# Decay attention: the mask of diagonal blocks as a VectorE product on the probabilities in place of a TensorE product on the logits

### Which function is being tuned?

```python
logits = jnp.einsum('bhqd,bhkd->bhqk', qb, kh) * scale
logits = logits + cb[..., None] - c[:, :, None, :]      # cumulative log decay
mask = q_pos[:, None] >= k_pos[None, :]
logits = jnp.where(mask, logits, -jnp.inf)
p = jax.nn.softmax(logits, axis=-1)
return jnp.einsum('bhqk,bhkd->bhqd', p, vh)
```

### What was edited?

The matmul on the logits goes; the exponential is taken of the unmasked logits; VectorE multiplies the 128 by 128 diagonal part of the probabilities with a matrix of ones and zeros, in place, and `pv` of a diagonal block waits for that. The product of block n+1 (`dmask`) stands in the order right behind `pv` of block n, ahead of `orec`, `onorm`, the next `qk` and the filler of that chunk. The zeros and ones are made once from the matrix that was -30000 and 0.

```diff
+def on_diagonal(i):
+    qb, j = FOX_BLOCKS[i]
+    return j >= 4 * qb
...
 def order_fox(b):
     seq = [(h, i) for h in range(8) for i in range(len(FOX_BLOCKS))]
-    out = [[step for n in range(AHEAD) for step in (("qk", (b,) + seq[n]), ("exp", (b,) + seq[n]))]]
+    out = [[step for n in range(AHEAD) for step in (("qk", (b,) + seq[n]), ("exp", (b,) + seq[n]))]
+           + [("dmask", (b, 0, 0))]]
...
         chunk = [("pv", (b, h, i))]
+        if n + 1 < len(seq) and on_diagonal(seq[n + 1][1]):
+            chunk.append(("dmask", (b,) + seq[n + 1]))
...
                     m = nc.tensor.matmul(s[:, c0:512], lhsT=kq_tile(b, 0, h)[:, j * 128:(j + 1) * 128],
-                                         rhs=kq_tile(b, 1, h)[:, qb * 512 + c0:(qb + 1) * 512], start=True, stop=(r < 0))
-                    if r >= 0:
-                        e.wait_ge(s_ident, 2)
-                        m = nc.tensor.matmul(s[:, c0:c0 + 128], lhsT=ident_bf[:], rhs=mneg_bf[:], start=False, stop=True)
+                                         rhs=kq_tile(b, 1, h)[:, qb * 512 + c0:(qb + 1) * 512], start=True, stop=True)
                     m.then_inc(sem["qk"], 1)
                 elif kind == "pv":
...
-                    e.wait_ge(*at("exp", k))
+                    e.wait_ge(*at("dmask" if j >= 4 * qb else "exp", k))
...
-                    nc.vector.tensor_copy(out=mneg_bf[:], in_=mneg32).then_inc(s_ident, 1)
+                    nc.vector.tensor_scalar(out=keep_bf[:], in0=mneg32, scalar1=0.0, scalar2=1.0, op0=ALU.is_ge,
+                                            op1=ALU.mult).then_inc(s_ident, 1)
...
+                elif kind == "dmask":
+                    b, h, i = k
+                    qb, j = FOX_BLOCKS[i]
+                    c0 = (j - 4 * qb) * 128
+                    p = pbs[place[("exp", k)]][:, c0:c0 + 128]
+                    e.wait_ge(s_ident, 2)
+                    e.wait_ge(*at("exp", k))
+                    nc.vector.tensor_tensor(out=p, in0=p, in1=keep_bf[:], op=ALU.mult).then_inc(sem["dmask"], 1)
```

More of the change, by code:

```diff
@@ L672, in build_program @@
         ident_bf = sb("ident_bf", [128, 128], BF16)
-        mneg_bf = sb("mneg_bf", [128, 128], BF16)
+        keep_bf = sb("keep_bf", [128, 128], BF16)
         ones_bf = sb("ones_bf", [128, 128], BF16)
```

### What does the profiler show before the change?

How to read it: one execution, slowest core, us unless ns; L and a number is a source line. 1 busy time by engine, 2 the same in 40 slices (tenths; PEclk the granted TensorE clock), 3 DMA queues, 4 the chain that set the end, 5 groups by cost and what they waited for, 6 DMA issues and landing times.

```text
span 2955.0 us, 46050 instructions; the slowest of 8 cores (2943.6 to 2955.0 us)
## 1 busy us (share of the span) xinstructions
PE 2889.5 (98%) x15938; PEld 1405.5 (48%) x15938; DVE 1008.3 (34%) x1658; ACT 1278.6 (43%) x2194; POOL 209.8 (7%) x303
## 2 busy tenths in 40 slices
PE   5999999999999999999999999999999999999999
PEld 3555555444444444444445555554544444444444
DVE  3344444223343422122213444441334444221111
ACT  4677777233561432134116777751427514310110
POOL 1211000001000001000100000000000000000000
PEclk9999999999999999999999999999999999999999
DMA  8799502646323645565561312223552226434222
GB/s 176 88 122 126 59 14 32 73 65 80 37 34 43 198 116 139 165 187 137 135 108 22 48 25 33 34 43 42 84 64 29 51 50 210 131 119 159 96 81 104
DMA packets 273103, 262.88 MB, mean 89 GB/s; under 512 B 78410, under 2 KB 226032, under 8 KB 272880
## 3 DMA queue, kind: packets, MB, share of 16 engines
q0 software_dynamic: 169648, 153.65, 32.6%
q1 hardware_dynamic: 102304, 105.93, 13.6%
q10 hardware_dynamic: 928, 0.35, 0.1%
HBM read 293.99 MB, written 50.86 MB: 117 GB/s over the span
## 4 chain that ended last, share of the span: by engine, by line
PE 93%; DMA 2%; issue 2%; ACT 1%; DVE 1%; POOL 0%; DVEq 0%; ACTq 0%; POOLq 0%; SPq 0%
PE bank L988 75%; PE bank_tr L988 6%; PE bank L1064 4%; PE bank L1048 4%; PE bank L901 3%; DMA W<-w_in 1%; PE bank_tr L901 1%; DMA W<-w_fo 1%; PE bank L1052 0%; PE bank_tr L1015 0%; DMA W<-w_br_conv 0%; DMA VYC<-tmp 0%; DMA xt<-x 0%; ACT sq L1159 0%; ACT pb L1193 0%
## 5 line engine op out<-in xcount | busy, mean ns | idle before, releaser
L988 PE MATMUL bank<-R,W 128*128 128x512 bf16 x4440 | 1045.6, 379 | 5.4 <-ACT tmp L1233 4.1
L988 PEld LDWEIGHTS bank<-R,W 128*128 128x128 bf16 x4440 | 427.6, 98 | 490.2 <-issue 7.2
L1193 ACT ACTIVATE pb<-bank,bias_all,key_scale 128x512 bf16<-128x512 f32 (+3 forms) x640 | 440.1, 711 | 170.3 <-PE bank L1048 103.6
L988 PE MATMUL bank<-VYC,W 128*128 128x512 bf16 (+1 forms) x1600 | 363.0, 371 | 1.0 <-DMA W<-w_br_conv 0.8
L988 PE MATMUL bank<-R,VYC 128*128 128x512 bf16 x1472 | 328.2, 379 | 0.0
L1233 ACT ACTIVATE tmp<-bank 128x512 f32<-128x512 f32 x176 | 104.9, 597 | 471.6 <-PE bank L988 471.3
L1199 ACT ACTIVATE tmp<-bank 128x512 f32<-128x512 f32 x192 | 114.5, 597 | 440.1 <-PE bank L988 436.8
L1448 DVE TENSOR_TENSOR VYC<-bank,tmp 128x512 bf16<-128x512 f32 x176 | 121.7, 692 | 472.9 <-PE bank L988 398.7
L988 PEld LDWEIGHTS bank<-VYC,W 128*128 128x128 bf16 x1600 | 156.3, 98 | 178.3 <-issue 3.3
L1064 PE MATMUL bank<-VYC,pb 128*128 128x129 bf16 x2176 | 229.5, 221 | 6.8 <-DVE tmp L1358 4.4
L1064 PEld LDWEIGHTS bank<-VYC,pb 128*128 128x128 bf16 x2176 | 171.5, 98 | 133.7 <-issue 8.7
(11 more groups left out here) (136 smaller groups left out, 2542.1 us busy)
## 6 DMA issues: line engine op xcount, KB each, us to landing
W<-w_in POOLq DMA_DIRECT2D x62, 512.0 KB, 9.0
xt<-x SPq DMA_DIRECT2D x52, 512.0 KB, 6.2
Q<-out SPq DMA_DIRECT2D x64, 256.0 KB, 3.1
out<-Q SPq DMA_DIRECT2D x64, 256.0 KB, 3.2
VYC<-w_fg POOLq DMA_DIRECT2D x24, 512.0 KB, 7.4
W<-w_fu POOLq DMA_DIRECT2D x22, 512.0 KB, 5.4
VYC<-w_fu POOLq DMA_DIRECT2D x22, 512.0 KB, 4.2
W<-w_fo POOLq DMA_DIRECT2D x22, 512.0 KB, 4.8
```

Source lines behind the costliest of these rows:

```text
L988: m = nc.tensor.matmul(out, lhsT=l, rhs=r, start=(i == 0), stop=(i == len(pairs) - 1))
L1193: act(out=pbs[place[step]][:, c0:512], in_=bank[place[("qk", k)]][:, c0:512], func=AF.Exp, scale=key_scales(h, j // 4)[:, j % 4:j % 4 + 1] ...
```

### How fast was the old version?

| | before |
|---|---|
| time, median of 3 runs | 2988.12 us (2955.68 to 3231.02) |
| profiled execution: time, span of its slowest core | 2956.5 us, 2955.0 us |
| spans of the 8 cores | 2943.6 to 2955.0 us |
| busy TensorE (PE), its weight loads (PEld) | 2889.5 us (98%), 1405.5 us (48%) |
| busy VectorE (DVE), ScalarE (ACT), GpSimd (POOL) | 1008.3 us (34%), 1278.6 us (43%), 209.8 us (7%) |
| the chain that ended last | PE 93%, DMA 2%, issue 2%, ACT 1%, DVE 1% |
| mean granted TensorE clock of the cores | 0.997 to 0.999 |

### Faster or slower?

New time over old: 1.0234, so slower.

The kernel got slower: 3028.59 us (median of 4 runs, lowest 3026.97) against 2974.38 us (median of 4, lowest 2955.68). The ratio is 1.0234, with a 95% interval of 1.0193 to 1.0275: slower beyond the noise, while the interval does not settle on which side of 2% it lies. On the 2956 us of the profiled run before it is some 70 us.

What follows compares the result with a forecast made beforehand. TensorE was taken to bound the attention stage; 48 us of stalls for the mask less 14 us of removed matmuls gave 34 us on 2956 us, so 2990 us, 8 times in 10 between 2942 and 3038.

Steps and rivals of the forecast that it cites:

- The mechanism: Attention stage: TensorE bounds it; added VectorE products (0.2 us each, 50 us) cost nothing themselves, their place in the queue does.
- Two waits: P.V products in attention: about 1.9 us at a group's last diagonal block (353.02), 0.6 us at another's first (369.68).
- The removed matmuls: Mask matmuls on TensorE's path in attention: pipelined, some 55 ns each, 256 of them give back 14 us, 0.5%.
- the size of the mean wait: TensorE's stall for the mask in attention: 0.75 us for each of 64 groups of four diagonal blocks, 48 us.
- the forecast's upper figure: Strongest opposing case: the 1.9 us stall is common, 1.5 us per group, 96 - 14 = 82 us, 3038 us.
- The likeliest case: Whole kernel: 48 - 14 = 34 us more, 2990 us, 1.2% slower; within 2% given 0.76.
- slower by over 2%: Outcome class for the whole kernel's time, given a chance of 0.22.

### Why the time came out on the slow side of the forecast

**The main cause** of the 70 us, 2.3%, is a wait. The mask product of a diagonal block stands one block ahead in VectorE's in-order list, behind evictions and conv taps of the chunk before, and TensorE, which has no time to spare in attention, waits for it before its product with V: 74 times, 64.9 us on a core (core 5) where all waits ahead of the products with V had been 6.8 us. With the product queued two blocks ahead and nothing else changed the kernel took 2958.6 us in place of 3028.6; with a product of the same length in the same place but nobody waiting for it, 2945.9 us.

**The mechanism was forecast, in its place and form.** The forecast was that TensorE bounds attention, that the products' own time costs nothing, and that what counts is where the mask stands in VectorE's order. The 256 products alone cost about 1 us (2945.9 us against 2944.8 us without any mask), and with products of 2 columns in place of 128, waited for as before, the kernel still took 3021.7 us. The Trainium skill, "TensorE: Matmul & The Clock Gate", section "Architectural detail: the array is 16× 32×32, not 1× 128×128", calls the queues of ScalarE and VectorE strictly first in, first out; the trace agrees: at each of the 74 waits the mask started right behind the instruction ahead of it, though its exponential had ended 0.1 us or more before.

**Two waits were forecast one by one, and came so.** From the trace before, a wait of about 1.9 us was read off for the last diagonal block of one group (1.77 us measured, at 377 us) and one of 0.6 us for the first block of another (0.74 us, at 394 us).

**The removed matmuls** were put at 55 ns each, from the distance of two starts (373.65 and 373.70 us in the trace before), 14 us in all. Leaving out the mask altogether gave 11 to 15 us. The 219 ns that one such matmul is shown to last would have made it 56 us.

**The step that failed is the size of the mean wait:** 0.75 us for each of the 64 groups of four diagonal blocks, 48 us. It was drawn from two groups and shaded down because a stall lets VectorE catch up. Measured it is 64.9 / 64 = 1.01 us per group as the waits list counts it. The last block of a group alone, the one for which 1.9 us had been read off, had 40 waits and 45.4 us, nearly the whole forecast; the first had 6 waits and 6.1 us, and the two in between, for which nothing had been counted by itself, 28 waits and 13.4 us. Two more things belong to the price of a wait and were left out of the sum without a reason.

- A wait uncovers the end of the matmul before it, which at 72 of the 74 waits has 512 columns. Such a matmul is shown as 0.38 us, while four in a row take 1.03 us, so each starts 0.22 us after the one before; the waits list starts counting 0.16 us late, 74 times, about 12 us. This is an estimate from the rows, not tested by a run.
- The clock. Where TensorE had been idle for 3.0 us of 8, the granted clock fell. Two neighbouring windows of core 5 after the change, and a part of the second (length, busy time of TensorE, its weight loads, VectorE, ScalarE and GpSimd, clock, DMA share, GB/s):

```profile
339.00:347.00 8.00, 4.99 (x29) 2.23 (x28) 5.20 (x14) 3.37 (x6) 0.00 (x0) 0.91 0.08 16
347.00:355.00 8.00, 8.00 (x39) 3.60 (x38) 1.02 (x2) 3.32 (x7) 0.68 (x1) 0.66 0.09 18
347.00:349.00 2.00, 2.00 (x6) 0.65 (x5) 0.33 (x1) 0.78 (x1) 0.00 (x0) 0.50 0.26 54
```

A clock of 0.50 is the lower of the two levels, 1.2 GHz, and 0.66 over 8 us is a mix of it and of 2.4 GHz. TensorE is busy throughout the second window and yet does, by an estimate of 0.66 of 8 us, the work of 5.3 us. The Trainium skill, "TensorE: Matmul & The Clock Gate", Part 1, section "What's actually happening", says that the gate follows how busy TensorE has lately been and knows only half and full rate. The rows above agree: the clock begins to fall in the window with the idle time (0.91) and is lowest in one without any.

How much this is worth can be read from the cores, which all have the same waits but not the same clock. Two cores, first before and then after:

```profile
core 0: 2948.7 us, clock 0.999
...
core 2: 2953.9 us, clock 0.998
```

```profile
core 0: 3007.6 us, clock 0.998
...
core 2: 3028.3 us, clock 0.992
```

After the change core 0 had 66.1 us of waits for the mask and core 2 had 65.7 us. Core 0 grew by 58.9 us while its clock fell by 0.001; core 2 grew by 74.4 us while its clock fell by 0.006. The difference in growth is 15.5 us, and 0.005 of 3028 us is 15 us. One and the same core shows it too: in three runs of the kernel after core 0 took 3007.6, 3009.4 and 3024.6 us with clocks of 0.998, 0.997 and 0.992. Before the change every core was between 0.997 and 0.999 and the slowest took 2955.0 us. The slowest core sets the time, so a loss of clock on any core counts.

These terms can be added up on two cores that have all their matmul records; TensorE's idle time is the span less its busy time. On core 5 it grew from 57.7 to 117.4 us, by 59.7 us; with 98 waits in place of 43, at 0.16 us each (9 us), less 14 us of matmuls, plus 18 us for 0.006 of clock, that is 73 us, and the span grew by 75.2 us. On core 0, where the clock hardly moved, idle time grew from 60.5 to 112.4 us, by 51.9 us (the waits ahead of the products with V grew by 59.1 us, and other waits shrank by 7); plus 8 us for 95 waits in place of 44, less 14 us, plus 3 us for 0.001 of clock is 49 us, and the span grew by 58.9 us. So the account closes to within 3 us on one core and leaves 10 us without a name on the other.

**That the forecast's upper figure came close is luck in part.** A time of 3038 us was given for the case that the stall of 1.9 us is the common one, at 1.5 us per group, 96 us. The cost per group did come to (65 us of waits + 12 us of ends + 18 us of clock) / 64, about 1.5 us, on a core with the lower clock, less the 14 us of matmuls and 7 us of waits that went. But the stated cause was not the one seen: the mean wait was 0.9 us, 13 of the 74 were over 1.5 us, and the rest of the 1.5 us is uncovered ends and clock. The 3028.6 us lie inside the range of 2942 to 3038 us. The likeliest case, 1.2% slower, was half of the measured 2.3%; "slower by over 2%" was given a chance of 0.22, and the interval of the measured ratio, 1.0193 to 1.0275, lies mostly there.

**What stays open.** With the mask two blocks ahead, 26 waits and 16.2 us remain on core 5, and close to 13 us separate that kernel (2958.6 us) from the one in which nobody waits for the product (2945.9 us). In the latter 8.8 us of other waits ahead of the products with V are back on that core, so the waits differ by 7 us only. Whether an order in which the mask also passes the evictions ahead of it would win those 13 us was not tried. The clock was not varied by itself: its share is read from cores and runs of one kernel, not from an experiment.

### What carries over to other kernels?

A short step moved here from the bounding engine to one that was 44% busy in this stage was not paid for by its duration but by its place. So write down, for each consumer, what stands ahead of the new step in its engine's order and when that ends. If the path is TensorE's, give the step as many blocks of lead as its input allows; one block more turned 1.023 into 1.001 here. And price each wait at TensorE with its uncovered end and with the clock it may cost, above all for the slowest core: 65 us of waits became 75 us of span on a core whose clock fell by 0.006.

### What did the runs show of the hardware?

- A VectorE product of two bf16 tiles of 128 by 128 took 0.218 us and one of 128 by 2 took 0.152 us: 126 columns more cost 0.066 us, so about two thirds of such a step does not depend on its columns.
- The product with V that had waited for the mask started 0.15 us after the mask's end (median of the 74 waits of core 5; 376.59 + 0.22 to 376.96 us in the timeline above).
- At 345 us the granted clock fell although no single wait there was long: two waits of 1.30 and 1.70 us, within 4 us, stood about its fall, and for the next 2 us from 347 us on it was 0.50 with TensorE busy throughout.
- Cores that ran the same program with waits of the same length (64.8 to 66.4 us) were granted mean clocks from 0.992 to 0.998 and differed by 20.7 us in span; one of them, core 0, had 0.998 in one run and 0.992 in another, 17.0 us longer.
